# A hybrid diffusion layer on eight cores: one more head of skew, w_v in quarters beside the own heads, six held feature blocks at the end

**Profile.** The page is one execution under the profiler, slowest core; times in us unless marked ns, Lnnn a source line. Parts: engine busy times, 40 slices in busy tenths (PEclk is TensorE's granted clock), DMA queues, the critical chain, the costliest instruction groups (busy, mean ns, idle before and its releaser), DMA issues.

```text
span 2229.6 us, 33122 instructions; the slowest of 8 cores (2221.9 to 2229.6 us)
## 1 busy us (share of the span) xinstructions
PE 2084.6 (93%) x13264; PEld 1218.1 (55%) x13264; DVE 825.9 (37%) x1151; ACT 577.0 (26%) x853; POOL 128.8 (6%) x243
## 2 busy tenths in 40 slices
PE   5766979999999999999999999999999999999994
PEld 5553434444445665655666655656655656665652
DVE  3444889995214485321111221224321111221214
ACT  3337778885111221111000111111111000111100
POOL 0000101100000000000000000000000000000000
PEclk9877979999999999999999999999999999999997
DMA  9998757778428797896555555556895555555553
GB/s 235 242 183 145 125 90 119 119 119 171 85 38 179 167 182 133 144 172 114 108 95 104 105 95 107 101 97 127 183 220 106 101 99 107 97 102 107 95 95 114
DMA packets 50405, 285.73 MB, mean 128 GB/s; under 512 B 5840, under 2 KB 6992, under 8 KB 23888
## 3 DMA queue, kind: packets, MB, share of 16 engines
q0 software_dynamic: 34416, 224.15, 58.5%
q1 hardware_dynamic: 15840, 59.48, 7.9%
HBM read 488.85 MB, written 18.89 MB: 228 GB/s over the span
## 4 chain that ended last, share of the span: by engine, by line
PE 83%; DVE 8%; DMA 5%; issue 2%; ACT 2%; DVEq 0%; ACTq 0%; SPq 0%; POOLq 0%
PE ps L154 83%; DMA w_ada<-w_ada 2%; DMA xso<-x_oth 1%; DMA w_ff<-w_ff 1%; DVE uxc L323 1%; DVE MH L327 1%; DVE oxc L323 1%; DVE xA L323 1%; DVE TI L319 1%; DVE TI L323 1%; ACT L309 0%; DVE MH L316 0%; DVE hT L319 0%; DVE OMH L327 0%; DVE MH L319 0%
## 5 line engine op out<-in xcount | busy, mean ns | idle before, releaser
L154 PE MATMUL ps<-h2T,w_ff 128*128 128x512 bf16 (+1 forms) x4096 | 671.2, 327 | 3.3 <-DMA w_ff<-w_ff 3.0
L154 PE MATMUL ps<-aT,w_ff 128*128 128x512 bf16 (+1 forms) x4096 | 666.3, 326 | 0.0
L154 PEld LDWEIGHTS ps<-h2T,w_ff 128*128 128x128 bf16 x4096 | 400.5, 98 | 271.1 <-issue 8.1
L154 PEld LDWEIGHTS ps<-aT,w_ff 128*128 128x128 bf16 x4096 | 400.1, 98 | 265.5
L309 ACT ACTIVATE aT<-ps 128x512 bf16<-128x512 f32 (+1 forms) x256 | 124.9, 490 | 881.0 <-DVE ps L314 881.0
L323 DVE SCALAR_TENSOR_TENSOR xA<-ps,modT,xA 128x512 f32<-128x512 f32 (+1 forms) x160 | 98.8, 617 | 608.1 <-PE ps L154 608.1
L314 DVE TENSOR_SCALAR ps<-ps 128x512 f32<-128x512 f32 (+1 forms) x256 | 144.4, 566 | 475.6 <-PE ps L154 475.6
L173 POOL DMA_DIRECT2D w_ff<-w_ff x128 | 67.6, 528 | 1252.9 <-PE ps L154 1240.1
L309 ACT ACTIVATE sq<-xA 128x512 f32<-128x512 f32 x90 | 47.1, 523 | 343.0 <-DVE xA L323 336.0
L154 PE MATMUL ps<-sqo,ones 128*128 128x256 f32 (+1 forms) x352 | 85.6, 404 | 26.2 <-ACT sqo L309 18.8
L154 PE MATMUL ps<-hTo,w_x 128*128 128x512 bf16 (+1 forms) x384 | 75.8, 354 | 24.3 <-DVE hTo L316 24.3
(11 more groups left out here) (107 smaller groups left out, 1335.7 us busy)
## 6 DMA issues: line engine op xcount, KB each, us to landing
w_ff<-w_ff POOLq DMA_DIRECT2D x128, 1024.0 KB, 8.9
w_ada<-w_ada POOLq DMA_DIRECT2D x48, 1024.0 KB, 16.6
w_out<-w_out POOLq DMA_DIRECT2D x16, 1024.0 KB, 13.3
xso<-x_own SPq DMA_DIRECT2D x6, 2048.0 KB, 17.7
y_own<-xA SPq DMA_DIRECT2D x32, 384.0 KB, 5.5
xso<-x_oth SPq DMA_DIRECT2D x4, 2048.0 KB, 24.2
w_x<-w_x POOLq DMA_DIRECT2D x16, 512.0 KB, 17.1
xA<-x_res SPq DMA_DIRECT2D x16, 384.0 KB, 19.5
```

What stands on the lines that cost most here:

```text
L154: ins = E.matmul(m[0], lhsT=m[1], rhs=m[2], start=m[3], stop=m[4])
```

**Timings so far.**

- median of 3 runs: 2230.57 us (2229.32 to 2231.06)
- profiled execution, its own time: 2231.48 us
- profiled execution, span of its slowest core: 2229.6 us (cores 2221.9 to 2229.6)
- TensorE matmul busy: 2084.6 us, 93%
- VectorE busy: 825.9 us, 37%
- ScalarE busy: 577.0 us, 26%
- granted TensorE clock, mean of each core: 0.97
- share of the chain that ended last: TensorE 83%, VectorE 8%, DMA 5%

**Computes.**

```python
shift1, scale1, gate1, shift2, scale2, gate2 = _modulation(cond, p['w_ada'], p['b_ada'])
h = _rmsnorm(x, p['norm1_g']) * (1.0 + scale1) + shift1
proj = h @ p['w_in']                                   # (B, L, D_IN)
y_rg = proj[..., :D_RG]
x_rg = proj[..., D_RG:2 * D_RG]
uv = jax.nn.gelu(proj[..., 2 * D_RG:])
xc = _centred_dwconv(x_rg, p['conv_w'], p['conv_b']).astype(jnp.float32)
hf, hf_last = _rglru_dir(xc, h0[:, 0], ..., False)     # a * h + sqrt(1 - a^2) * (i * x)
hb, hb_last = _rglru_dir(xc, h0[:, 1], ..., True)
rg_out = jax.nn.gelu(y_rg) * (hf + hb).astype(x.dtype)
ch_out = _chunk_sgu(uv[..., :D_CH], uv[..., D_CH:], p['sgu_w'], p['sgu_b'], n_chunks)
mix = jnp.concatenate([rg_out, ch_out], axis=-1) @ p['w_out']
x = x + gate1 * mix
h2 = _rmsnorm(x, p['norm2_g']) * (1.0 + scale2) + shift2
ff = jnp.square(jax.nn.relu(h2 @ p['w_ff1'])) @ p['w_ff2']
x = x + gate2 * ff                                     # then a final RMSNorm
```

**Change tried.**

- The other half's gates (oth_te) run two heads ahead of the scan, not one; OTA, OTI and OMH have three buffers each, and the square root of the next head is issued before its conv. The ScalarE scaling of hT (own_progress) comes later, and the gates of own head 0 one head earlier.
- w_v is stored in four quarters of 256 columns. Two of them are multiplied beside the own heads: heads 0 to 4 take the first (the first head two steps of six, the next four one each), heads 5 and 6 the second. u of head 0 moves beside own head 7, u of heads 1 and 2 behind the loop (before, heads 0 to 2 were beside own heads 5 to 7).
- From the output projection on the ring has 4 more units.
- In the last half of the last group, feature blocks 10 to 15 are held: all their first token tiles (512) are computed, then the statistics of that tile, then all their second tiles (256), with the final scaling and the stores of the first tile between them; then those of the second tile.

```diff
         src[("u", h)] = (w_u[h], 1, (16, 128))
         src[("out", h)] = (w_out[h], 2, (16, 256))
     for i in range(4):
-        src[("v", i)] = (w_v[i], 2, (8, 512))
+        src[("v", i)] = (w_v[i], 2, (16, 256))
     for i in range(32):
         src[("ff1", i)] = (w_ff1[i], 2, (16, 256))
     for hf in range(2):
...
 
     issued = []
     head = [0]
+    nunit = [NUNIT]
     live = []
     nxt = [0, 0]
 
+    def unit_at(p):
+        return RING + p * UNIT if p < NUNIT else X16 + (p - NUNIT) * UNIT
+
     def ring_place(n):
         p = head[0]
-        if p + n > NUNIT:
+        if p < NUNIT < p + n:
+            p = NUNIT
+        if p + n > nunit[0]:
             p = 0
         return p
 
...
         span = set()
         for _, q, u in live:
             span.update(range(q, q + u))
-        return not any(k in span for k in range(p, p + n)) and used + n <= NUNIT
+        return not any(k in span for k in range(p, p + n)) and used + n <= nunit[0]
 
     def ring_issue():
         if order is None:
...
             ap, n, shp = src[key]
             p = ring_place(n)
             if not ring_free(p, n):
-                free = [q for q in range(0, NUNIT - n + 1) if ring_free(q, n)]
+                free = [q for q in range(0, nunit[0] - n + 1) if not q < NUNIT < q + n and ring_free(q, n)]
                 if not free:
                     return
                 p = free[0]
-            tile = at(RING + p * UNIT, [128, shp[0], shp[1]], BF16, "w_" + key[0])
+            tile = at(unit_at(p), [128, shp[0], shp[1]], BF16, "w_" + key[0])
             T.dma("pool", tile[:, :, :].rearrange("p a b -> p (a b)"), ap, f"ring{nxt[0] % 16}")
             live.append((nxt[0], p, n))
             issued.append(tile)
...
             ap, n, shp = src[key]
             p = ring_place(n)
             head[0] = p + n
-            return at(RING + p * UNIT, [128, shp[0], shp[1]], BF16, "w_" + kind), len(rec) - 1
+            return at(unit_at(p), [128, shp[0], shp[1]], BF16, "w_" + kind), len(rec) - 1
         n = nxt[1]
         nxt[1] += 1
         assert order[n] == key, (order[n], key)
...
     nbank[0] = 7
     pgi[0] = 6
 
-    oxr = [at(r5 + 4096, [128, 1028], F32, "oxr"), at(X16, [128, 1028], F32, "oxr")]
+    oxr = [at(r5 + 4096, [128, 1028], F32, "oxr"), at(CH + 14528, [128, 1028], F32, "oxr")]
     oxc = [at(r5 + 8224 + i * 4096, [128, 1024], F32, "oxc") for i in range(2)]
     oxb = at(r5 + 16416, [128, 1024], BF16, "oxb")
     assert r5 + 18464 <= SB_END
-    OTA = [at(GY + i * 12288, [128, 1024], F32, "OTA") for i in range(2)]
-    OTI = [at(GY + i * 12288 + 4096, [128, 1024], F32, "OTI") for i in range(2)]
-    OMH = [at(GY + i * 12288 + 8192, [128, 1024], F32, "OMH") for i in range(2)]
+    OTA = [at(o_, [128, 1024], F32, "OTA") for o_ in (GY, GY + 12288, X16)]
+    OTI = [at(o_ + 4096, [128, 1024], F32, "OTI") for o_ in (GY, GY + 12288, X16)]
+    OMH = [at(o_ + 8192, [128, 1024], F32, "OMH") for o_ in (GY, GY + 12288, X16)]
     def conv(dst, xr, lo, n, wname, h):
         ts(dst, xr[:, lo:lo + n], pkc(wname, h * 4), pkc("CONVB", h), ALU.mult, ALU.add)
         for k in (1, 2, 3):
...
         ts(oxb[:, :], oxc[h % 2][:, :], 1.0, None, ALU.mult)
 
     def oth_te(h):
-        s = h % 2
+        s = h % 3
         g = 16 + h
         for gw, hb, dst in ((gao, hba, OTA[s]), (gio, hbi, OTI[s])):
             for t in range(2):
...
         act(OTA[s][:, :], OTA[s][:, :], AF.Exp, bias=c1h[:, g:g + 1], scale=c1h[:, g:g + 1])
 
     def oth_pre(h):
-        s = h % 2
+        s = h % 3
         ts(OMH[s][:, :], OMH[s][:, :], 1.0, -0.25, ALU.min, ALU.mult)
-        stt(OTI[s][:, :], OTI[s][:, :], 1.0, oxc[s][:, :], ALU.add, ALU.mult)
+        stt(OTI[s][:, :], OTI[s][:, :], 1.0, oxc[h % 2][:, :], ALU.add, ALU.mult)
 
     def oth_sqrt(h):
-        s = h % 2
+        s = h % 3
         act(OMH[s][:, :], OMH[s][:, :], AF.Sqrt, bias=cst[:, 1:2], scale=1.0)
 
     def oth_scan(h):
-        s = h % 2
+        s = h % 3
         tt(OTI[s][:, :], OTI[s][:, :], OMH[s][:, :], ALU.mult)
         scan(rev(OMH[s][:, :]), rev(OTA[s][:, :]), rev(OTI[s][:, :]), pkc("H0O", h))
         for d, sl in ((0, 1), (1, 0)):
...
     W = 1548
     WB = 6208
     cho = at(CH, [128, 8, NOWN], BF16, "cho")
-    gu = [at(o_, [128, NOWN], F32, "gu") for o_ in (X16, X16 + 6144, R5 + 12288)]
+    gu = [at(o_, [128, NOWN], F32, "gu") for o_ in (R5, R5 + 6144, R5 + 12288)]
+    vt = at(X16, [128, 12, 512], BF16, "vt")
     o = X16 + 12288
     uxr = at(o, [128, W], F32, "uxr")
     uxc = [at(o + (1 + i) * WB, [128, W], F32, "uxc") for i in range(2)]
...
             act(gu[h % 3][:, t * 512:(t + 1) * 512], p, AF.Gelu_apprx_tanh)
         release(n)
 
+    def v_pairs(q, w, js):
+        for j in js:
+            p = bank()
+            for k in range(2):
+                ci = 2 * j + k
+                T.mm([(p[:, k * 256:(k + 1) * 256], hT[:, c, ci * 128:(ci + 1) * 128], w[:, c, :], c == 0, c == 15) for c in range(16)])
+            act(vt[:, 2 * j:2 * j + 2, (q % 2) * 256:(q % 2 + 1) * 256], pair(p), AF.Gelu_apprx_tanh)
+
     def own_conv(h):
         ts(uxr[:, 520:522], both[:, 2 * h:2 * h + 2], pkc("SEL", 1), None, ALU.mult)
         ts(uxr[:, 1546:1547], both[:, 2 * h:2 * h + 1], pkc("SEL", 0), None, ALU.mult)
...
     oth_conv(0)
     oth_ev(1, (xp[2], xp[3], xp[5]))
     oth_te(0)
-    own_progress()
     oth_conv(1)
     oth_x(2)
     oth_pre(0)
+    oth_te(1)
+    oth_sqrt(0)
+    own_progress()
+    oth_conv(2)
+    oth_x(3)
     for h in range(8):
-        oth_sqrt(h)
-        if h == 7:
-            own_gates(0, 0)
         oth_scan(h)
-        if h + 1 < 8:
-            oth_te(h + 1)
         if h + 2 < 8:
-            oth_conv(h + 2)
-        if h + 3 < 8:
-            oth_x(h + 3)
+            oth_te(h + 2)
         if h + 1 < 8:
             oth_pre(h + 1)
+            oth_sqrt(h + 1)
+        if h + 3 < 8:
+            oth_conv(h + 3)
+        if h + 4 < 8:
+            oth_x(h + 4)
         if h == 2:
             for b in [uxr] + uxc:
                 clear(b)
...
             own_cast(0)
         if h == 5:
             own_x(1)
+        if h == 6:
+            own_gates(0, 0)
         if h == 7:
             own_conv(1)
             own_pre(0, 0)
...
     own_pre(0, 1)
     own_cast(1)
     own_x(2)
+    wsT = at(SB_END - 2048, [128, 8, 128], BF16, "wsT")
+    sgb = at(X16 + 12288, [128, 8, 128], F32, "sgb")
+    T.dma("pool", wsT[:, :, :].rearrange("p a b -> p (a b)"), sgu_wT, "wsT")
     for h in range(8):
         blocks = [late.pop(0) for _ in range(2)]
         own_sqrt(h, 0)
         own_sqrt(h, 1)
         own_scan(h, 0)
         own_y(h)
+        if h == 0:
+            wq = acquire("v", 0)
+        if h < 5:
+            v_pairs(0, wq[0], (range(0, 2), (2,), (3,), (4,), (5,))[h])
+        if h == 4:
+            release(wq[1])
+        if h == 5:
+            wq = acquire("v", 1)
+        if h in (5, 6):
+            v_pairs(1, wq[0], range(3 * h - 15, 3 * h - 12))
+        if h == 6:
+            release(wq[1])
+        if h == 7:
+            own_u(0)
         mod_block(*blocks[0])
         if h + 1 < 8:
             own_gates(h + 1, 0)
         if h + 2 < 8:
             own_conv(h + 2)
+        if h == 5:
+            T.dma("sp", sgb[:, :, :], bass.AP(sgub_d.tensor, 0, [[0, 128], [128, 8], [1, 128]]), "sgb")
         if h + 1 < 8:
             own_pre(h + 1, 0)
         mod_block(*blocks[1])
...
             own_cast(h + 2)
         if h + 3 < 8:
             own_x(h + 3)
-        else:
-            own_u(h - 5)
         own_out(h)
     T.dma("sp", st_d, st_t[:, :], "st", final=True)
 
-    wsT = at(SGU, [128, 8, 128], BF16, "wsT")
-    sgb = at(SGU + 2048, [128, 8, 128], F32, "sgb")
-    T.dma("sp", sgb[:, :, :], bass.AP(sgub_d.tensor, 0, [[0, 128], [128, 8], [1, 128]]), "sgb")
-    T.dma("pool", wsT[:, :, :].rearrange("p a b -> p (a b)"), sgu_wT, "wsT")
-    VT = R5
-    vt = at(VT, [128, 12, 512], BF16, "vt")
     for vb in range(2):
-        wv = [acquire("v", kb * 2 + vb) for kb in range(2)]
-        for ci in range(12):
-            p = bank()
-            T.mm([(p, hT[:, c, ci * 128:(ci + 1) * 128], wv[c // 8][0][:, c % 8, :], c == 0, c == 15) for c in range(16)])
-            act(vt[:, ci, :], p, AF.Gelu_apprx_tanh)
-        for _, n in wv:
+        for q in (2, 3) if vb == 1 else ():
+            w, n = acquire("v", q)
+            v_pairs(q, w, range(6))
             release(n)
         for hh in range(4):
             h = vb * 4 + hh
-            if h > 2:
+            if h > 0:
                 own_u(h)
             for t in range(3):
                 pm = bank()
...
                 tt(cho[:, h, t * 512:(t + 1) * 512], pm, gu[h % 3][:, t * 512:(t + 1) * 512], ALU.mult)
     mod_late()
     nbank[0] = 8
+    nunit[0] = NUNIT + 4
+    ring_issue()
 
     XA = SB_END - 49152
     TMP = R5
...
             if len(todo) > 1:
                 stat_sum()
 
-    def stat_end():
+    def stat_tile(o_, n_):
```

(49 more changed lines are left out.)

**Estimate beforehand.** The prediction took VectorE to bound the own-head loop narrowly, with TensorE idle time to use. Hand-over, loop and tail summed as 10 + 7 + 14 = 31 us: 2230.6 - 31 = 2199.6 us, predicted as 2199, range 2187 to 2211.

**Outcome.** The kernel now needs 0.98% less time.

The kernel after takes 0.9902 of the time of before (95% interval 0.9885 to 0.9919): about 22 us less than 2230.8 us, that is some 2209 us. The single runs behind the ratio are 2207.2, 2208.4, 2208.8 and 2212.0 us; two others, of 2298 and 2344 us, had one die at a lower clock and are left out. The profiled execution took 2207.21 us, with a span of 2205.5 us against 2229.6 us before.

What follows compares the result with a forecast made beforehand.

Steps and rivals of the forecast that it cites:

- Hand-over: Other half's heads to own heads: oxb wait of 7.90 us nearly goes, ScalarE wait largely stays; 10 us saved.
- Own loop: Own-head loop: VectorE bounds it narrowly; five heads with extra work turn TensorE-bound and lose idle time; 7 us saved.
- Tail: Behind the last matmul: 30.3 us falls to about 16, as most scaling and stores run beside six tiles; 14 saved.
- The chance of faster: Whole kernel: 0.95 for faster by over 0.2%, against 0.02 within and 0.03 slower.

Runs made afterwards that it cites:

- the skew alone: Kernel before with the other half's heads skewed by one more and own head 0's gates one head earlier, nothing else; ratio 1.0003 (0.9986 to 1.0019).

**Why the prediction was right in its total and wrong in its parts.**

The change makes the kernel some 22 us faster (0.9902 of before, some 2209 us), of 31 predicted (2199 us, range 2187 to 2211), because TensorE's waits and the end behind it got shorter in three places of about equal weight. First, four more units of the weight ring take 7.3 us out of the first MLP projection: with them alone the kernel took 0.9951 of before, 11 us less with an interval of 6 to 16, and no other stretch moved by more than it differs between cores. Second, the hand-over from the other half's heads to the own ones is 7 us shorter, and that stays on the slowest cores only because half of w_v is now loaded and used inside the own-head loop: the skew alone gave nothing (1.0003), the v quarters alone came out 3 us slower (1.0014), both together saved 4.9 us (0.9978). Third, the held feature blocks make what follows the start of the last statistics 11.6 us shorter and pay 5.9 us of it back as TensorE time ahead of it. Ring and held blocks together saved 15 us (0.9933).

- **Hand-over, predicted 10 us, measured 7.** The mechanism was stated wrongly: the wait for the last other head "should nearly go" because its input is ready a head earlier. TensorE also asks a head earlier. Core 2, which is among the slowest in both kernels, waits 5.72 us there in place of 7.90, and 5.30 for ScalarE in place of 6.34. Most of the gain is small waits: one of 4.82 us at the third head went and one of 3.09 us came, and three of 0.62 to 0.64 us at later heads went. All waits of core 2 between the first gates and the first y projection sum to 23.1 us before and 16.3 us after, with 103.0 and 102.8 us of matmul time, so they are the whole gain.
- **Hand-over, what was not asked: who is behind it.** With the skew alone its 7 us are lost whole on four cores, the slowest among them, right behind the own heads: two w_v loads leave together, 11 us before they are needed, and TensorE waits 1.0 to 5.9 us for them on the eight cores. The prediction added the terms as if each stood alone.
- **Own loop, predicted 7 us, measured 1.9** (358.7 to 356.8 us from the first y projection to the output projection). This is the step that failed: "VectorE bounds it narrowly", and so added TensorE work would use idle time. VectorE's 48.75 busy us of 50 was a coincidence. With one VectorE operation of 1.76 us taken out of each head the period, from one own head's y projection to the next, stayed 27.6 us on all cores, and VectorE was busy 44.88 us of the same 50. The period is TensorE's own order of work plus some 2.1 us in which it waits for PSUM banks of the gates, which ScalarE empties behind a table load and two exponentials; a v step of 3.5 us in front of the gates leaves that wait as it is, and the period became 31.1 us. The loop's seven waits of this kind come to 14.8 us before and after alike (core 2); the 2.4 us of waits that went are those of the mixing behind the loop. With 0.94 us of modulation work moved into the wait of each head, the loop became 3.3 us shorter, half of what was moved, because ScalarE then reached the gates 0.3 us later. The Trainium skill, "PSUM — Partial Sum Buffer", section "Specifications (TRN2)", gives 8 banks in each partition. This kernel sets one aside for the modulation and sends its tiles through the other seven in turn, and the trace agrees: x's second tile, the fourteenth behind the start of the gates, waits 1.61 us (core 4) and starts at 404.25, when ScalarE has emptied the seventh gate tile, begun at 403.44.
- **Tail, predicted 14 us, measured 5.7 net.** What stays behind the last evacuation is 19.2 us, not 16: statistics (3.1), reciprocal (1.75) and scaling (6.42) were sized rightly, but after the last scaling it is 7.8 us to the end, not 5. Those 7.8 us are not the landing of stores: the last store is issued by 2199.5 and a store lands some 1.8 us after its issue. SyncE, which issues them, then goes one by one through 109 waits for semaphores, some 0.05 us apart, to 2205.3, and the span ends at 2205.5. Before, there were 93, and the last store landed only 1.2 us before the end. The 16 more are those of the second tile's stores, which have semaphores of their own. That fewer such waits would end the kernel earlier was not tried. And a term was left out: TensorE stops 4 us between the two tiles for the first tile's statistics, and the 192 matmuls behind them took 22.24 us, where six tiles of 3.5 us would be 21. Part of that is TensorE's granted clock (1.00 is full speed): it was 0.57 over 4 us there, and where it stayed at 1.00, on six cores of the kernel with the held blocks and the larger ring alone, the same 192 matmuls took 21.12 us and the projection 1.7 us less. The start of the last statistics came 5.9 us later after the start of that projection (167.9 to 173.8 us), and from there to the end it is 17.5 us in place of 29.1: 5.7 us net, or 7.4 without the fall of the clock.
- **The ring, predicted nothing, measured 7.3 us.** The prediction has no term for the four units, which were seen as room for the held weights. They also work in the first MLP projection, where eight modulation blocks of 1 MB each stand between the weights. There TensorE waited 3.0 us for w_ff (core 2) and lost some 4 us more, mostly in the two blocks behind the longer waits (12.25 us in place of 10.56 each, at a granted clock of 0.87); with the four units alone it waits no more, and the stretch is 7.3 us shorter.

So the range held the time by luck: the three predicted terms came to 14.6 us of 31, about 2216 us and outside the range, and an overlooked gain of 7.3 us stood in for nearly half of what they lacked. The chance of faster was well placed: the one part that came out slower alone, the v quarters by 3 us, lost it in stretches that it does not touch.

**What to carry to other kernels.**

A busy share near 1 does not name the bound. Look whether the period of the loop is one engine's work plus a wait of fixed length, and put the added work inside that wait, not in front of it (here half of the 0.94 us moved for each head came back). Before two gains are added up, ask what the next transfer behind the shortened stretch is: it must be early by as much as the stretch lost. Where a buffer ring grows for one stage, price it in every stage that shares it. And at the very end of a kernel, count the waits that a queue still has to go through behind its last store.

**What the runs showed of the hardware.**

- A short wait costs more than its length. In the first MLP projection 64 matmuls took 10.56 us, and 12.25 us behind a wait of 1.35 us for weights, in a window (929:942) with a granted clock of 0.87. With the skew alone the window 530:550 with the 5.86 us wait has 0.83. In the kernel after, behind a wait of 2.58 us in the last projection, the clock was 0.50, the lower of its two levels (1.2 GHz), in the window 2164:2166 (core 6) and 1.00 from 2168 on; behind the same wait of 2.58 us it stayed at 1.00 on six cores of the kernel with the held blocks and the larger ring alone. Why is open.
- Stretches bound by TensorE and ScalarE repeat to 0.1 or 0.2 us over cores and kernels (193.2 us for seven heads on all cores; 1344.0 us from the MLP to the last reciprocal with the larger ring), except where the clock falls on some cores and not on others (1347.2 and 1348.9 us with the held blocks). The stretch ahead of the first gates, at a DMA share of 0.97, varies by 15 us.
- The table load between gates and exponentials took 1.28 us each time. The Trainium skill, "ScalarE: Activation LUTs", section "What ACT_TABLE_LOAD costs", gives about 1283 ns for the load and about 1380 ns for a drain beside it; the load agrees, and there is no room for the drain here: ScalarE's operation in front of one load ends at 398.77 us (396.91 + 1.86), the load starts at 398.79 and the next operation at 400.08. The measured 1.28 us count.
- The last 16 stores of 128 KB left 0.49 us apart and landed 1.8 us after their issue, at 246 GB/s over the window 2192:2200 (core 6); the 384 KB ones of before ran at 350 GB/s over 2210:2228 (core 2). After the last scaling the kernel before needs 6.7 us to its end and the kernel after 7.8, although its stores are a third of the size.
- A wait for a semaphore that is already met costs a queue some 0.05 us: SyncE went through 109 of them, 17 ns long each, from 2199.1 to 2205.3 at the end of the kernel after, the last three quarters of them after the last store had landed.
